# Conv scratch moved out of five residual tiles, memory key and value units in one row, mix-out from tile 4

### What is the reference?

```python
z = rmsnorm(x, ln_g) @ w_in                # q, k, v, g | bg, cg, hin
u = cg * hin                               # short gated convolution, 3 taps
conv_out = bg * (conv_w[0]*u_pad[:, :T] + conv_w[1]*u_pad[:, 1:T+1] + conv_w[2]*u_pad[:, 2:T+2])
x = x + concatenate([ret_out, conv_out]) @ w_mix_out
hm = rmsnorm(mem, ln_mem_g)
mk, mv = hm @ w_mk, hm @ w_mv              # both are outputs, and feed the cross-attention
...                                        # memory cross-attention, SwiGLU FFN, final norm
```

### What does the change do?

Five things are changed. The convolution's accumulators `cacc` go from `RX` to `oo`, the staging tile `mst` of the mk and mv stores goes to `Sf` and gets four buffers instead of two, and the other scratch of the rounds is packed into columns 0 to 7941 of `RX`. Tiles 4 and up of `x` are then free of scratch: 6 and 7 are loaded when the retention ends, 4, 5 and 8 between stores of the first three rounds; 0, 2 and 3 are issued when the last memory unit is done, and 1 when the stores of the convolution state have landed. In each round the order becomes cg, hin, mk, mk, mv, mv, bg (before: cg, hin, mk, bg, mk, mv, mv with the second mk between the halves of bg), in the list of blocks as on TensorE. The transposes of the keys write PSUM banks 0 and 1 instead of bank 6. Mix-out's first column block takes the tiles in the order 4 to 8, 0 to 3. Four loads of cached keys (`load_part`) wait for the fifth product of mix-out instead of the last one of `proj`. The list of semaphores gains d_mst2 and d_mst3.

```diff
@@ -40,7 +40,7 @@
 VALUES = [(i, cb) for i in VTILES[:-2] for cb in range(2)] + [(i, cb) for cb in range(2) for i in VTILES[-2:]]
-XORDER = [6, 7, 8, 0, 1, 2, 3, 4, 5]
+XORDER = [4, 5, 6, 7, 8, 0, 1, 2, 3]
@@ -169,10 +169,10 @@
             block(("mk", 2 * i), w_mk, 2 * i, 16)
-            block(("bg", i), w_bg, i, 16)
             block(("mk", 2 * i + 1), w_mk, 2 * i + 1, 16)
...
             block(("mv", 2 * i + 1), w_mv, 2 * i + 1, 16)
+            block(("bg", i), w_bg, i, 16)
         for cb in range(4):
@@ -252,15 +252,15 @@
-        cacc = rx(0, 2 * T).rearrange("p (a t) -> p a t", a=2)
-        hmT2 = rxb(2304, 4096).rearrange("p (k t) -> p k t", k=KC)
-        scT = rx(4352, 256).rearrange("p (c k) -> p c k", c=8)
+        cacc = oo[:, :, :]
+        hmT2 = rxb(0, 4096).rearrange("p (k t) -> p k t", k=KC)
+        scT = rx(2048, 256).rearrange("p (c k) -> p c k", c=8)
+        scsT = rx(2304, 256).rearrange("p (c k) -> p c k", c=8)
+        upads = rx(2560, 320).rearrange("p (a s k) -> p a s k", a=2, s=NSEQ)
+        upad = [rx(2880, TP + 2), rx(6916, TP + 2)]
+        mkb = rxb(3908, 1024).rearrange("p (a t c) -> p a t c", a=2, t=2)
         cg_sb = rx(4608, 2 * TE).rearrange("p (a t) -> p a t", a=2)
-        upads = rx(6916, 320).rearrange("p (a s k) -> p a s k", a=2, s=NSEQ)
-        mst = rx(7236, 512).rearrange("p (a c) -> p a c", a=2)
-        mkb = rxb(7748, 1024).rearrange("p (a t c) -> p a t c", a=2, t=2)
-        scsT = rx(8260, 256).rearrange("p (c k) -> p c k", c=8)
-        upad = rx(9216, 2 * (TP + 2)).rearrange("p (a t) -> p a t", a=2)
+        mst = Sf[:, :, :].rearrange("p h e -> p (h e)").rearrange("p (a c) -> p a c", a=4)
         xres = RX[:, :].rearrange("p (t d) -> p t d", t=NT)
@@ -576,12 +576,13 @@
                 w.wait_ge("a_mkb", 2 * i + 2)
-                claim(6)
+                b = i % 2
+                claim(b)
                 for c in range(2):
                     for t in range(2):
-                        ins = e.transpose(psb(6)[:, 256 * c + 128 * t:256 * c + 128 * t + 128], mkb[:, i % 2, t, 128 * c:128 * c + 128], identb[:])
+                        ins = e.transpose(psb(b)[:, 256 * c + 128 * t:256 * c + 128 * t + 128], mkb[:, i % 2, t, 128 * c:128 * c + 128], identb[:])
                 ins.then_inc(S["p_mt"], 1)
-                free[6] = (("a_mkt", i + 1),)
+                free[b] = (("a_mkt", i + 1),)
@@ -606,17 +607,17 @@
                 mem_keys(2 * cp)
+                mem_keys(2 * cp + 1)
+                mem_keys_to_features(2 * cp)
+                mem_values(2 * cp)
+                mem_keys_to_features(2 * cp + 1)
+                mem_values(2 * cp + 1)
                 s = weights(("bg", cp))
...
                         free[b] = (("v_bg", 3 * (2 * cp + c) + i + 1),)
-                    mem_keys_to_features(2 * cp + c)
-                    if c == 0:
-                        mem_keys(2 * cp + 1)
                 read_by[W["bg", cp]] = ("p_cv", 6 * cp + 6)
-                mem_values(2 * cp)
-                mem_values(2 * cp + 1)
@@ -970,8 +971,10 @@
                 k = n.next("mst")
-                w.wait_ge("d_mst%d" % (k % 2), 16 * (k // 2))
-                copy(mst[:, k % 2, :], psf(b, 256)).then_inc(S["a_mst"], 1)
+                w.wait_ge("a_sp", 16)
+                w.wait_ge("v_st", 64)
+                w.wait_ge("d_mst%d" % (k % 4), 16 * (k // 4))
+                copy(mst[:, k % 4, :], psf(b, 256)).then_inc(S["a_mst"], 1)
@@ -985,7 +988,7 @@
                 w.wait_ge("d_ss1", 128)
-                copy(mkT[:, 2 * i:2 * i + 2, :].rearrange("p c t -> p (c t)"), psb(6)[:, 0:512]).then_inc(S["a_mkt"], 1)
+                copy(mkT[:, 2 * i:2 * i + 2, :].rearrange("p c t -> p (c t)"), psb(i % 2)[:, 0:512]).then_inc(S["a_mkt"], 1)
@@ -1000,11 +1003,10 @@
                 mem_keys(2 * cp)
-                for c in range(2):
-                    mem_keys_to_features(2 * cp + c)
-                    if c == 0:
-                        mem_keys(2 * cp + 1)
+                mem_keys(2 * cp + 1)
+                mem_keys_to_features(2 * cp)
                 mem_values(2 * cp)
+                mem_keys_to_features(2 * cp + 1)
                 mem_values(2 * cp + 1)
@@ -1319,7 +1321,7 @@
                 c = k % 2
-                up, us = upad[:, c, :], upads[:, c]
+                up, us = upad[c], upads[:, c]
                 w.wait_ge("p_cv", 6 * (k // 2) + 2 + c + 1)
@@ -1557,11 +1559,11 @@
                 if key == ("mixo", 2, 0):
-                    w.wait_ge("p_cv", 24)
+                    w.wait_ge("p_o", 5)
                     for g in range(4):
                         load_part(g)
-                    w.wait_ge("v_st", 64)
-                    w.wait_ge("a_sp", 16)
+                    for k in range(4):
+                        w.wait_ge("d_mst%d" % k, 64)
                     e.memset(q32, 0.0).then_inc(S["g_zq"], 1)
@@ -1661,25 +1663,27 @@
             w.wait_ge("v_cat", 16)
-            for t in (6, 7, 8):
+            for t in (6, 7):
                 e.dma_start(out=xres[:, t, :], in_=xsrc[t]).then_inc(S["d_x%d" % t], 16)
...
                 w.wait_ge("a_mst", k + 1)
-                e.dma_start(out=dst[:, 256 * i:256 * i + 256], in_=mst[:, k % 2, :]).then_inc(S["d_mst%d" % (k % 2)], 16)
+                e.dma_start(out=dst[:, 256 * i:256 * i + 256], in_=mst[:, k % 4, :]).then_inc(S["d_mst%d" % (k % 4)], 16)
+                if k in (3, 7, 11):
+                    t = {3: 4, 7: 5, 11: 8}[k]
+                    e.dma_start(out=xres[:, t, :], in_=xsrc[t]).then_inc(S["d_x%d" % t], 16)
             w.wait_ge("v_nb", 16)
...
             e.dma_start(out=scs, in_=scsT.rearrange("p c k -> p (c k)")).then_inc(S["d_sco"], 16)
-            w.wait_ge("v_bg", 24)
             w.wait_ge("p_mk", 32)
-            for t in (0, 1, 2):
+            e.dma_start(out=xres[:, 0, :], in_=xsrc[0]).then_inc(S["d_x0"], 16)
+            w.wait_ge("v_c1", 24)
+            w.wait_ge("v_c2", 24)
+            w.wait_ge("p_mt", 8)
+            for t in (2, 3):
                 e.dma_start(out=xres[:, t, :], in_=xsrc[t]).then_inc(S["d_x%d" % t], 16)
-            w.wait_ge("d_mst0", 128)
-            w.wait_ge("d_mst1", 128)
             w.wait_ge("d_sco", 32)
-            w.wait_ge("p_mt", 8)
-            for t in (3, 4, 5):
-                e.dma_start(out=xres[:, t, :], in_=xsrc[t]).then_inc(S["d_x%d" % t], 16)
+            e.dma_start(out=xres[:, 1, :], in_=xsrc[1]).then_inc(S["d_x1"], 16)
             w.wait_ge("p_gu", 8 * NG)
...
             for t in range(NT):
```

More of the change, by code:

```diff
@@ L76 @@
 SEMS = (
-    "d_idf d_idb d_perm d_gst d_tab d_rot d_tabr d_xl0 d_xl1 d_xl2 d_sl0 d_sl1 d_ss0 d_ss1 d_srp d_sct d_mst0 d_mst1 d_sco "
[1 row of a table added]
     "d_x0 d_x1 d_x2 d_x3 d_x4 d_x5 d_x6 d_x7 d_x8 d_c0 d_c1 d_c2 d_c3 d_c4 d_c5 d_c6 d_c7 d_gbc d_y0 d_y1 "
```

### What did one profiled run look like?

How to read it: one execution, slowest core, us unless ns; L and a number is a source line. 1 busy time by engine, 2 the same in 40 slices (tenths; PEclk the granted TensorE clock), 3 DMA queues, 4 the chain that set the end, 5 groups by cost and what they waited for, 6 DMA issues and landing times.

```text
span 2451.1 us, 33227 instructions; the slowest of 8 cores (2430.4 to 2451.1 us)
## 1 busy us (share of the span) xinstructions
PE 2221.1 (91%) x13521; PEld 1162.9 (47%) x13769; DVE 657.7 (27%) x1116; ACT 464.7 (19%) x915; POOL 138.7 (6%) x214
## 2 busy tenths in 40 slices
PE   3989988889999679899689999999999999989998
PEld 2544545455555334555335455455445445534543
DVE  1333546552222115111113300310310310012117
ACT  2541124651111113233213200000000000000013
POOL 0000011200000100001110000000000000000000
PEclk9999999999999889999799999999999999999999
DMA  8425125537656932469985133333333323342333
GB/s 191 151 93 86 35 76 138 141 92 155 112 106 123 200 81 50 83 125 150 169 153 99 35 69 69 69 69 69 69 69 69 68 57 63 60 98 52 66 72 155
DMA packets 45257, 238.37 MB, mean 97 GB/s; under 512 B 5716, under 2 KB 9396, under 8 KB 23988
## 3 DMA queue, kind: packets, MB, share of 16 engines
q0 software_dynamic: 28800, 174.14, 39.2%
q1 hardware_dynamic: 16308, 62.09, 7.3%
HBM read 389.75 MB, written 20.59 MB: 167 GB/s over the span
## 4 chain that ended last, share of the span: by engine, by line
PE 83%; DMA 9%; DVE 3%; issue 3%; ACT 1%; POOL 0%; DVEq 0%; SPq 0%; another core or an unknown queue 0%; ACTq 0%; POOLq 0%
PE PS L369 49%; PE PS L820 14%; PE PS L624 8%; PE PS L403 4%; DMA SL<-ck 2%; DMA SL<-w_v 2%; DMA RX<-xp 1%; PE PS L567 1%; PE PS L360 1%; DMA SL<-w_cg 1%; DMA scs<-RX 1%; DMA SL<-cv 1%; PE PS L707 1%; DVE RA L1253 1%; DVE RX L1196 1%
## 5 line engine op out<-in xcount | busy, mean ns | idle before, releaser
L369 PE MATMUL PS<-RH,SL 128*128 128x128 bf16 (+2 forms) x6342 | 1079.8, 327 | 22.1 <-DMA SL<-w_cg 11.2
L369 PEld LDWEIGHTS PS<-RH,SL 128*128 128x128 bf16 x6480 | 552.6, 98 | 537.0 <-issue 31.7
L820 PE MATMUL PS<-SL,RA 128*128 128x512 bf16 x1270 | 292.5, 382 | 22.1 <-DVE RX L1482 11.5
L1491 DVE TENSOR_TENSOR RA<-oo,PS 128x512 bf16<-128x512 f32 x132 | 65.2, 549 | 627.7 <-PE PS L369 627.7
L1135 ACT ACTIVATE oo<-PS 128x512 f32<-128x512 f32 x132 | 55.2, 491 | 927.5 <-PE PS L369 927.5
L820 PEld LDWEIGHTS PS<-SL,RA 128*128 128x128 bf16 x1296 | 126.6, 98 | 178.7 <-issue 31.2
L369 PE MATMUL PS<-RA,SL 128*128 128x512 bf16 (+1 forms) x954 | 178.0, 341 | 9.9 <-ACT RH L845 4.8
L1482 DVE TENSOR_TENSOR RX<-RX,PS 128x512 f32<-128x512 f32 x180 | 123.1, 687 | 220.4 <-PE PS L820 211.9
L624 PE MATMUL PS<-SL,RA 128*128 128x512 bf16 x563 | 128.8, 388 | 32.8 <-DVE RX L1373 22.1
L845 ACT ACTIVATE RX<-PS 128x512 bf16<-128x512 f32 (+7 forms) x130 | 77.4, 621 | 372.7 <-PE PS L369 178.3
L369 PEld LDWEIGHTS PS<-RA,SL 128*128 128x128 bf16 x976 | 85.3, 98 | 94.2 <-issue 12.0
(11 more groups left out here) (181 smaller groups left out, 1431.5 us busy)
## 6 DMA issues: line engine op xcount, KB each, us to landing
SL<-w_gate POOLq DMA_DIRECT2D x22, 1024.0 KB, 8.0
SL<-w_up POOLq DMA_DIRECT2D x22, 1024.0 KB, 12.4
SL<-w_down POOLq DMA_DIRECT2D x18, 1024.0 KB, 10.4
RX<-xp SPq DMA_DIRECT2D x16, 1024.0 KB, 7.1
SL<-ck POOLq DMA_DIRECT2D x28, 512.0 KB, 10.2
SL<-cv POOLq DMA_DIRECT2D x28, 512.0 KB, 9.5
RX<-xprev SPq DMA_DIRECT2D x8, 1024.0 KB, 13.9
MKV<-sret SPq DMA_DIRECT2D x16, 512.0 KB, 4.1
```

The lines of the kernel that those rows point to most:

```text
L369: ins = e.matmul(psf(b, m), s[:, kc, 128 * c:128 * c + 128], src[:, kc, t0:t0 + m], start=kc == 0, stop=kc == KC - 1)
L820: ins = e.matmul(psf(b), hid[:, (4 * g + k_) % 16, 128 * t:128 * t + 128], s[:, k_, 512 * (cb % 2):512 * (cb % 2) + 512], start=g == gs[0] ...
L1491: e.tensor_tensor(out=hid[:, k % 16, t0:t0 + m], in0=gsb[:, t0:t0 + m], in1=psf(b, m), op=ALU.mult).then_inc(S["v_hid"], 1)
```

### How long did it take before?

| | before |
|---|---|
| time, median of 3 runs | 2456.22 us (2455.21 to 2457.13) |
| profiled execution, its own time | 2452.65 us |
| its span, slowest core (core 0) | 2451.1 us |
| spans of the 8 cores | 2430.4 to 2451.1 us |
| mean granted TensorE clock, core 0 | 0.970 |
| TensorE matmul busy | 2221.1 us (91%) |
| TensorE's share of the chain that ended last | 83% |
| DMA's share of that chain | 9% |

### What was expected?

TensorE was taken to bound this stretch, so the gain is its idle time: 50.0 us of waits plus 8 us of clock recovery minus 1.5 us for bg's last eviction, 56.5 us, giving 2400 us, range 2394 to 2412.

### Faster or slower?

Change in run time: -1.3%.

The changed kernel takes 2425.51 us (median of 4 runs, 2424.32 to 2426.82) against 2456.68 us for the kernel before in the same runs: ratio 0.9872, 95% interval 0.9855 to 0.9889, so 31 us or 1.3% faster. Forecast were 2400 us and a range of 2394 to 2412.

What follows compares the result with a forecast made beforehand.

Steps and rivals of the forecast that it cites:

- The wait of the adds for x, 22.1 us, would vanish.: At mix-out: VectorE's adds waited 22.1 us for tiles of x, five of which would now be there beforehand.
- The fear that x1, behind the store of the convolution state, comes late: At mix-out: likeliest shortfall, tile 1 of x loaded only after the state's store, perhaps costing some microseconds.
- The waits for w_cg, w_mix_out and bank 6, 11.2 + 9.9 + 6.8 us, would vanish.: Rounds and mix-out's first weights: slots freed earlier and transposes moved to banks 0 and 1 remove these three waits.
- The clock's recovery would bring 8 us.: TensorE after the removed waits: four restarts at the lower clock, 1.7 to 2.5 us each, about 8 us back.
- The last eviction of bg ahead of mix-out would cost 1.5 us.: Between last projection and mix-out: bg's last VectorE eviction, formerly covered by memory units, now stands exposed, costing 1.48 us.
- The slowest core should gain nearly all that the waits cost.: Across cores: other even cores show nearly the same waits, odd ones end 15 us earlier, so the slowest gains nearly all.
- bg's must land within three units of 7.3 us: Rounds: deadline for bg's load behind the memory units; the load took 20.6 us before the change.
- at least 7 us apart: Loads in the rounds: issues now come at least 7 us apart, the reason to doubt that contention doubles bg's load time.
- an outside chance: Four rounds: doubled contention makes bg wait some 19 us each, 76 us, about 2476 us; chance of slower 0.02.

### Why was the prediction right in direction and wrong in size?

The forecast was 2400 us (2394 to 2412), 56.5 us under the kernel before; measured are 2425.5 us, 31 us under it. **The main cause of the outcome is twofold: mix-out no longer waits for tiles of x, which gave 23.8 us with the lower clock around that wait; and in the four rounds most of what the vanished waits gave, 27.9 us, went into new waits for bg's weights, 15.3 us on the slowest core with a lower clock behind them, because their load is asked for only some 11 us before it is used and needs 13 to 15.**

Point by point, on core 0:

- *The wait of the adds for x, 22.1 us, would vanish.* Right in kind: 2.8 us are left, three waits of 0.9 us, and two of the three waits in the old sum were such short ones (22.1 less the longest, 20.3). So 19.3 us of waiting went. With only the new buffers, and the old order of a round, it was gone just the same. Mix-out up to the first query product fell from 160.3 to 136.5 us. The fear that x1, behind the store of the convolution state, comes late was unfounded: no add waited for a tile of x on DMA.
- *The waits for w_cg, w_mix_out and bank 6, 11.2 + 9.9 + 6.8 us, would vanish.* Right: 0.3 us are left of the last.
- *The clock's recovery would bring 8 us.* Wrong in the rounds: three new waits for bg's weights were each followed by 50 matmuls of 10 to 11 us instead of 8.3, together 6.9 us, more than the 4.2 us lost there before (10.88 and 10.00 against 8.35 us; the second is the line below, of the chain before). At mix-out it came: the granted clock of that stage rose from 0.92 to 1.00 and TensorE's busy time fell by 4.0 us, from 135.3 to 131.3.

```profile
742.09 10.00 PE PS L369 x50
```
- *The last eviction of bg ahead of mix-out would cost 1.5 us.* Nearly: the wait is 2.2 us.
- *The slowest core should gain nearly all that the waits cost.* The earlier cores of the pairs gained more, 33 to 42 us, where the later ones gained 24 to 28: the new waits fell mostly on the later cores, 14.2 to 15.3 us against 3.8 to 7.8.
- *The failing step: "bg's must land within three units of 7.3 us", with issues "at least 7 us apart", and so no wait for bg in the sum.* A unit, the products of one mk or mv block with both its halves, takes 3.5 us, as the chain before the change already showed (32 matmuls, 16 for each half), and 7.3 us are about two units:

```profile
568.58 3.49 PE PS L567 x32
```

The time between request and use is therefore about 11 us, not 22, and the issues come 3.5 us apart, while the same prediction quoted 20.6 us for that load before the change. With the right unit a wait for bg would have been a term of the sum and not an outside chance: by the quoted 20.6 us nearly 10 us in each of four rounds, which makes 2438 us of the forecast 2400. The load then took 13 to 15 us on this core, which left 3 to 5 us of waiting a round, plus the clock behind it.

The rounds were to shrink by 27.9 + 4.2 - 1.5 = 30.6 us and shrank by 5.7. Missing are 24.9 us; 15.3 for bg, 2.1 for mv's second block, 0.3 for a bank, 0.7 for the eviction's excess and 6.9 for the clock make 25.3.

That this deadline is the cause, and not the bytes of a round, is shown by moving blocks to a fifth slot in columns of x. With bg there, its waits fell from 15 us to zero, a wait of 5.1 us for the second mv block appeared, and the rounds took 224.1 us instead of 242.9. With the second mv block there instead, so that bg's load is issued one unit sooner, no wait for weights was left, the rounds took 218.1 us and the kernel 2404.9 us (ratio 0.9799, 0.9784 to 0.9814), within the range forecast for the change. All seven blocks of a round are still loaded in both. Both kernels also load two tiles of x within the rounds, and in the changed kernel's fourth round, where none is loaded until 2 us before bg's block lands, bg was still waited for 3.6 us: those loads are not to blame. Holding back the blocks that follow bg's left 12.5 to 14.5 us of its waits on the later cores. So what counts is when it is asked for. That the block just ahead of it counts too is a reading and not shown apart: with mv's block moved away from ahead of it, bg's landed in 10.8 us (median) instead of 14.1, and was issued one unit sooner at the same time.

The two halves of the change taken apart: the new buffers with the old order took 2430.0 us at best, against 2451.0 for the best run of the kernel before beside it, so they carry some 21 us of the 31. The new order with the old two staging buffers took 2437.8 us at best, 13 us less, and had a wait of 20.4 us of its own, for the stores of mk. Best against best is all there is: as ratios the two are not clear at 95% (0.9943 and 0.9948, intervals up to 1.0009 and 1.0004).

Left open: why one core of each pair gets bg's block in 10.8 to 12.1 us (medians) and the other in 13.4 to 14.5. The core that ended later was nearly always the one served more slowly, in every kernel here; no run had one core of a pair idle. Open too is why the kernel with no waits for weights gained 24.5 us in its rounds over the changed one and only 15.7 us in all: its slowest core was 7.0 us slower behind mix-out.

### What carries over to other kernels?

When a change reorders work over a ring of slots, write down for each load the product that frees its slot and the product that needs it, and count the time between them in durations from the rows, with a check of what one row's count of matmuls stands for. A wait removed at one block tends to come back at the block whose distance became the shortest; here bg's load was asked for 38 us before its use (601.4 and 639.6 us, with the cg and hin products in between) and is now asked for three short units before it, and that made bg that block. And here short products in a row asked for blocks faster (every 3.5 us) than they arrived (every 6 to 8 us): a block that is used at the end of such a burst must have its slot free before the burst, not within it.

### What did the runs show of the hardware?

- Loads issued every 3.5 to 4.9 us landed in order, at 5.8 to 7.8 us per block of 2.1 MB, on the later core of a pair in the round looked at, each later one taking longer from issue to landing: 11.0, 15.3, 17.6, 19.8, 22.2 us.
- The two cores of a pair did not share alike: bg's block took 13.2 to 15.3 us on core 0, 10.5 to 11.4 us on core 1, and their spans differ by 30 us after the change (2425.3 and 2394.8). With no wait for weights left, cores 0 and 1 differ by 12 us (2402.7 and 2390.4).
- An idle time of under 5 us was enough for the lower clock: behind a wait of 4.6 us, 50 matmuls took 10.98 us instead of 8.32, at a mean granted clock of 0.75. Behind waits of 4.0 and 3.6 us they took 9.98 and 10.90 us, and behind the first of the four, 3.2 us, 8.31 us at the full clock; before the change they took 8.34 us behind a wait of 3.6 us. So waits of the same length had different outcomes, and it does not follow every time.
